# Uneven token chunks in the last output projection of a two-layer hybrid decoder step

## What was changed

The last projection (l = 1) and its normalisation go by chunks of 384, 384 and 288 tokens; the first projection stays at three of 352. The number of steps, matmuls and instructions is the same; their widths follow the chunk. Buffers for the normalisation of layer 1 get a width of 384, at addresses of their own, and the last chunk's per-token statistics use 72 partitions instead of 88. As the pieces of mx_lo stay 352 tokens wide, a step 0 of 384 tokens now waits for the piece of chunk 1 too.

```diff
+PARTS_OUT = (((0, CH), (CH, CH), (2 * CH, CH)), ((0, 384), (384, 384), (768, 288)))
+PART_MAX = 384
...
+        x_res1 = place("x_res1", [P, 2, PART_MAX], Z0 + 10 * ROWS)
+        ln_sq1 = place("ln_sq1", [P, KX, PART_MAX], at["x_res1"])
+        ln_sum1 = place("ln_sum1", [P, 2, PART_MAX], Z0 + 14 * ROWS)
...
+        def size(l, c):
+            return PARTS_OUT[l][c][1]
+
+        def part(l, c):
+
+            return slice(PARTS_OUT[l][c][0], sum(PARTS_OUT[l][c]))
...
-            src = (x["xT"], x1d)[l][:, t, chunk(c)]
-            sp.dma_start(x_res[:, n % 2, :], src).then_inc(xr_in[n % 2], 16)
+            src = (x["xT"], x1d)[l][:, t, part(l, c)]
+            sp.dma_start(x_res[l][:, n % 2, 0:size(l, c)], src).then_inc(xr_in[n % 2], 16)
...
             if l == 1 and t == 0:
-                pe.wait_ge(mxs_ready, HI_BEFORE[1] + KM + c)
-            out = bank(n % 6, n=CH)
+                pe.wait_ge(mxs_ready, HI_BEFORE[1] + KM + min(c + 1, NCH - 1))
+            out = bank(n % 6, n=size(l, c))
...
-                pe.matmul(out, w_hi[:, (u + 1) % 2, kk], mx_hi[:, k, chunk(c)], start=(k == 0), stop=False)
+                pe.matmul(out, w_hi[:, (u + 1) % 2, kk], mx_hi[:, k, part(l, c)], start=(k == 0), stop=False)
...
-            dve.scalar_tensor_tensor(res[:, t, chunk(c)], x_res[:, n % 2, :], ALPHA, bank(n % 6, n=CH),
+            dve.scalar_tensor_tensor(res[:, t, part(l, c)], x_res[l][:, n % 2, 0:size(l, c)], ALPHA, bank(n % 6, n=size(l, c)),
...
+        NT_LAST = size(1, LAST) // 4
...
-                mm = pe.matmul(ps[0:NW, 7, j:j + 1], ln_sum[:, LAST % 2, j * NW:j * NW + NW], ones[:, 0:1],
+                mm = pe.matmul(ps[0:NT_LAST, 7, j:j + 1], ln_sum[1][:, LAST % 2, j * NT_LAST:j * NT_LAST + NT_LAST], ones[:, 0:1],
...
-                    act.activation(ln_sq[:, 4 * h:4 * h + 4, :], half(res, h, c), ACT.Square).then_inc(ln_q, 1)
+                    act.activation(sq[:, 4 * h:4 * h + 4, :], half(res, l, h, c), ACT.Square).then_inc(ln_q, 1)
...
-                store(o["y"][:, :, chunk(c)], res[:, :, chunk(c)])
+                store(o["y"][:, :, part(1, c)], res[:, :, part(1, c)])
```

More of the change, by code:

```diff
@@ L202, in build @@
         sig = place("sig", [P, NCH, CH], Z0 + 14 * ROWS)
[L203 to L206, removed]
+        x_res0 = place("x_res0", [P, 2, CH], Z0 + 10 * ROWS)
+        ln_sq0 = place("ln_sq0", [P, KX, CH], at["x_res0"])
+        ln_sum0 = place("ln_sum0", [P, 2, CH], at["ln_sq0"])
+        assert at["ln_sum0"] <= Z0 + 14 * ROWS
+        x_res1 = place("x_res1", [P, 2, PART_MAX], Z0 + 10 * ROWS)
+        ln_sq1 = place("ln_sq1", [P, KX, PART_MAX], at["x_res1"])
+        ln_sum1 = place("ln_sum1", [P, 2, PART_MAX], Z0 + 14 * ROWS)
+        assert at["ln_sq1"] <= Z0 + 14 * ROWS and at["ln_sum1"] <= Z0 + 15 * ROWS
+        x_res, ln_sq, ln_sum = (x_res0, x_res1), (ln_sq0, ln_sq1), (ln_sum0, ln_sum1)
         cursor[0] = S0
@@ L677, in pe_step @@
             if l == 1 and t == 0:
-                pe.wait_ge(mxs_ready, HI_BEFORE[1] + KM + c)
-            out = bank(n % 6, n=CH)
+                pe.wait_ge(mxs_ready, HI_BEFORE[1] + KM + min(c + 1, NCH - 1))
+            out = bank(n % 6, n=size(l, c))
             for k in range(KM):
                 kk = slice(k * P, k * P + P)
-                pe.matmul(out, w_hi[:, (u + 1) % 2, kk], mx_hi[:, k, chunk(c)], start=(k == 0), stop=False)
-                pe.matmul(out, w_hi[:, (u + 1) % 2, kk], mx_lo[:, k, chunk(c)], start=False, stop=False)
-                mm = pe.matmul(out, w_lo[:, (u + 1) % 2, kk], mx_hi[:, k, chunk(c)], start=False, stop=(k == KM - 1))
+                pe.matmul(out, w_hi[:, (u + 1) % 2, kk], mx_hi[:, k, part(l, c)], start=(k == 0), stop=False)
+                pe.matmul(out, w_hi[:, (u + 1) % 2, kk], mx_lo[:, k, part(l, c)], start=False, stop=False)
+                mm = pe.matmul(out, w_lo[:, (u + 1) % 2, kk], mx_hi[:, k, part(l, c)], start=False, stop=(k == KM - 1))
             mm.then_inc(z_ready, 1)
@@ L694, in dve_step @@
                 dve.wait_ge(z_free, ZI[(l, t, c)])
-                total = ln_sum[:, c % 2, :]
-                first = res[:, 0, chunk(c)] if t == 1 else total
+                total = ln_sum[l][:, c % 2, 0:size(l, c)]
+                first = res[:, 0, part(l, c)] if t == 1 else total
                 if t >= 2:
                     dve.wait_ge(ln_a, (KX - 1) * (NCH * l + c) + t - 1)
-                dve.tensor_tensor(total, first, res[:, t, chunk(c)], ALU.add).then_inc(ln_a, 1)
+                dve.tensor_tensor(total, first, res[:, t, part(l, c)], ALU.add).then_inc(ln_a, 1)
         WARM = 20
@@ L869, in pe_norm @@
                     pe.wait_ge(ln_c, 2 * n)
-                pe.matmul(bank(6, n=CH), ones[:, :], ln_sum[:, c % 2, :], start=True, stop=True).then_inc(ln_s, 1)
+                pe.matmul(bank(6, n=size(l, c)), ones[:, :], ln_sum[l][:, c % 2, 0:size(l, c)], start=True, stop=True).then_inc(ln_s, 1)
             else:
@@ L874, in pe_norm @@
                 pe.wait_ge(ln_t, sums_before(n) + 1)
-                pe.matmul(bank(7, n=CH), ones[:, :], ln_sum[:, c % 2, :], start=True, stop=True).then_inc(ln_v, 1)
+                pe.matmul(bank(7, n=size(l, c)), ones[:, :], ln_sum[l][:, c % 2, 0:size(l, c)], start=True, stop=True).then_inc(ln_v, 1)
         def pe_keep_warm(pe, n):
@@ L880, in pe_keep_warm @@
                 pe.matmul(ps[:, 0, 0:P], ones[:, :], ones[:, :], start=True, stop=True)
+        NT_LAST = size(1, LAST) // 4
         def token_root(a, b):
-            return stat[0:NW, 40 + a:40 + b]
+            return stat[0:NT_LAST, 40 + a:40 + b]
         def pe_token_squares(pe):
@@ L894, in pe_token_squares, with half @@
             for j in range(4):
-                mm = pe.matmul(ps[:, 6, j * NW:j * NW + NW], token_root(j, j + 1).to_broadcast([NW, P]),
-                               ident[0:NW, 0:NW], start=True, stop=True)
+                mm = pe.matmul(ps[:, 6, j * NT_LAST:j * NT_LAST + NT_LAST], token_root(j, j + 1).to_broadcast([NT_LAST, P]),
+                               ident[0:NT_LAST, 0:NT_LAST], start=True, stop=True)
             mm.then_inc(ln_s, 1)
         def wide(ap):
-            return ap.unsqueeze(1).to_broadcast([P, KX // 2, CH])
-        def half(buf, h, c):
-            return buf[:, 4 * h:4 * h + 4, chunk(c)]
+            return ap.unsqueeze(1).to_broadcast([P, KX // 2, ap.shape[-1]])
+        def half(buf, l, h, c):
+            return buf[:, 4 * h:4 * h + 4, part(l, c)]
         def dve_norm_pieces(dve, v, l):
@@ L909, in piece @@
                 h = int(what[-1]) if what[-1] in "01" else 0
-                r = half(res, h, c)
-                root = ln_sq[:, 0, :]
+                r = half(res, l, h, c)
+                sq = ln_sq[l][:, :, 0:size(l, c)]
+                root = sq[:, 0, :]
                 if what.startswith("centre"):
                     dve.wait_ge(ln_s, n + 1)
-                    dve.scalar_tensor_tensor(r, wide(bank(6, n=CH)), -1.0 / D, r, ALU.mult, ALU.add).then_inc(ln_c, 1)
+                    dve.scalar_tensor_tensor(r, wide(bank(6, n=size(l, c))), -1.0 / D, r, ALU.mult, ALU.add).then_inc(ln_c, 1)
                 elif what.startswith("sum"):
@@ L918, in piece @@
                         for a in (4, 2):
-                            v.then(dve.tensor_tensor(ln_sq[:, 0:a, :], ln_sq[:, 0:a, :], ln_sq[:, a:2 * a, :], ALU.add))
-                        dve.tensor_tensor(ln_sum[:, c % 2, :], ln_sq[:, 0, :], ln_sq[:, 1, :], ALU.add).then_inc(ln_t, 1)
+                            v.then(dve.tensor_tensor(sq[:, 0:a, :], sq[:, 0:a, :], sq[:, a:2 * a, :], ALU.add))
+                        dve.tensor_tensor(ln_sum[l][:, c % 2, 0:size(l, c)], sq[:, 0, :], sq[:, 1, :], ALU.add).then_inc(ln_t, 1)
                     else:
@@ L923, in piece @@
                         for a in (2, 1):
-                            v.then(dve.tensor_tensor(ln_sq[:, 4 * h:4 * h + a, :], ln_sq[:, 4 * h:4 * h + a, :],
-                                                     ln_sq[:, 4 * h + a:4 * h + 2 * a, :], ALU.add))
+                            v.then(dve.tensor_tensor(sq[:, 4 * h:4 * h + a, :], sq[:, 4 * h:4 * h + a, :],
+                                                     sq[:, 4 * h + a:4 * h + 2 * a, :], ALU.add))
                         if h:
-                            dve.tensor_tensor(ln_sum[:, c % 2, :], ln_sq[:, 0, :], ln_sq[:, 4, :], ALU.add).then_inc(ln_t, 1)
+                            dve.tensor_tensor(ln_sum[l][:, c % 2, 0:size(l, c)], sq[:, 0, :], sq[:, 4, :], ALU.add).then_inc(ln_t, 1)
                 elif what == "root":
@@ L937, in piece @@
                     for m in (0, 2):
-                        dve.tensor_tensor(res[:, m:m + 2, chunk(c)], res[:, m:m + 2, chunk(c)],
-                                          bank(6, n=CH).unsqueeze(1).to_broadcast([P, 2, CH]), ALU.mult).then_inc(ln_n, 1)
+                        dve.tensor_tensor(res[:, m:m + 2, part(l, c)], res[:, m:m + 2, part(l, c)],
```

(25 more changed lines are left out.)

## What the kernel has to compute

```python
mixed = jnp.concatenate([y_c * jax.nn.silu(g_c), y_d * jax.nn.silu(g_d), y_m * jax.nn.silu(g_m)], axis=-1)
sub = mixed @ w_out                      # (tokens, 1280) @ (1280, 1024)
x = layer_norm(DEEPNORM_ALPHA * x + sub, ln_g[l], ln_b[l])
# layer_norm: mu = mean(x); var = mean((x - mu)**2); (x - mu) * rsqrt(var + eps) * g + b
```

## The kernel as it stood

| | |
|---|---|
| median of three runs | 1410.33 us (1409.92 to 1412.29) |
| the profiled execution | 1412.89 us, span 1411.1 us |
| mean granted clock of TensorE | 0.993 |
| busy: PE / DVE / ACT / POOL | 98% / 57% / 41% / 8% of the span |
| chain that ended last | PE 89%, DVE 6%, ACT 3%, issue 2% |
| lines 682 to 684 (both output projections), in that chain | 5% each |

### Profiler output for the unedited kernel

The page is one execution under the profiler, slowest core; times in us unless marked ns, Lnnn a source line. Parts: engine busy times, 40 slices in busy tenths (PEclk is TensorE's granted clock), DMA queues, the critical chain, the costliest instruction groups (busy, mean ns, idle before and its releaser), DMA issues.

```text
span 1411.1 us, 24496 instructions
## 1 busy us (share of the span) xinstructions
PE 1381.4 (98%) x9830; PEld 1229.5 (87%) x9830; DVE 804.1 (57%) x1509; ACT 582.8 (41%) x1044; POOL 113.3 (8%) x213
## 2 busy tenths in 40 slices
PE   9999999999999999999999999999999999999996
PEld 9988999767667665579998888999999999999996
DVE  4487843174665765555886345324445658545676
ACT  4169511145566564532553233214553125212343
POOL 1000000000001315600002000010000010000000
PEclk9999999999999999999999999999999999999998
DMA  5201132220001036745556110124434030114562
GB/s 212 62 30 46 31 122 90 84 92 14 1 1 64 13 90 208 224 157 180 175 192 252 61 75 31 60 61 67 69 60 113 31 104 32 47 58 155 171 217 96
DMA packets 59298, 135.75 MB, mean 96 GB/s; under 512 B 9001, under 2 KB 37898, under 8 KB 58418
## 3 DMA queue, kind: packets, MB, share of 16 engines
q1 hardware_dynamic: 48882, 112.45, 24.2%
q0 software_dynamic: 10160, 21.56, 6.5%
q10 hardware_dynamic: 144, 0.18, 0.0%
HBM read 120.65 MB, written 13.50 MB: 95 GB/s over the span
## 4 chain that ended last, share of the span: by engine, by line
PE 89%; DVE 6%; ACT 3%; issue 2%; DVEq 0%; ACTq 0%
PE ps L553 14%; PE ps L555 14%; PE ps L554 14%; PE ps L682 5%; PE ps L683 5%; PE ps L684 5%; PE ps L1094 3%; PE ps L1106 2%; PE ps L1135 2%; PE ps L1263 2%; PE ps L3070 1%; PE ps L566 1%; PE ps L1782 1%; PE ps L1840 1%; PE ps L3079 1%
## 5 line engine op out<-in xcount | busy, mean ns | idle before, releaser
L553 PE MATMUL ps<-x_hi,w_hi 128*128 128x352 f32 x1288 | 425.9, 331 | 0.0
L555 PE MATMUL ps<-x_hi,w_lo 128*128 128x352 f32 x1288 | 414.7, 322 | 0.0
L554 PE MATMUL ps<-x_lo,w_hi 128*128 128x352 f32 x1288 | 414.1, 321 | 0.0
L553 PEld LDWEIGHTS ps<-x_hi,w_hi 128*128 128x128 f32 x1288 | 242.5, 188 | 10.0 <-issue 9.5
L554 PEld LDWEIGHTS ps<-x_lo,w_hi 128*128 128x128 f32 x1288 | 243.3, 189 | 1.3 <-issue 1.0
L555 PEld LDWEIGHTS ps<-x_hi,w_lo 128*128 128x128 f32 x1288 | 242.3, 188 | 0.0
L495 ACT ACTIVATE w_hi<-w_raw 128x1024 fp32r<-128x1024 f32 (+1 forms) x105 | 121.2, 1155 | 250.1 <-PE ps L555 136.5
L501 DVE TENSOR_TENSOR w_lo<-w_raw,w_hi 128x1024 fp32r<-128x1024 f32 (+1 forms) x105 | 141.2, 1345 | 63.1 <-ACT w_hi L495 62.5
L682 PE MATMUL ps<-mx_hi,w_hi 128*128 128x352 f32 x480 | 157.5, 328 | 0.3 <-issue 0.2
L683 PE MATMUL ps<-mx_lo,w_hi 128*128 128x352 f32 x480 | 153.8, 320 | 0.0
L684 PE MATMUL ps<-mx_hi,w_lo 128*128 128x352 f32 x480 | 153.8, 320 | 0.0
(11 more groups left out here) (490 smaller groups left out, 1956.8 us busy)
## 6 DMA issues: line engine op xcount, KB each, us to landing
w_raw<-in_w_out SPq DMA_DIRECT2D x48, 640.0 KB, 3.9
w_raw<-in_w_in SPq DMA_DIRECT2D x57, 512.0 KB, 3.6
page<-in_cache_mla SPq DMA_DIRECT2D x128, 128.0 KB, 2.5
kvs<-in_mem_cache SPq DMA_DIRECT2D x16, 512.0 KB, 5.4
x_res<-in_xT SPq DMA_DIRECT2D x24, 176.0 KB, 2.3
x<-x_next POOLq DMA_DIRECT2D x3, 1408.0 KB, 7.2
x_res<-x SPq DMA_DIRECT2D x24, 176.0 KB, 2.4
w_mem<-in_w_mem SPq DMA_DIRECT2D x2, 2048.0 KB, 10.2
```

Of the source, the lines that this page charges most:

```text
L553: pe.matmul(out, w_hi[:, (u + 1) % 2, kk], x_hi[:, k, chunk(c)], start=(k == 0), stop=False)
L554: pe.matmul(out, w_hi[:, (u + 1) % 2, kk], x_lo[:, k, chunk(c)], start=False, stop=False)
L555: mm = pe.matmul(out, w_lo[:, (u + 1) % 2, kk], x_hi[:, k, chunk(c)], start=False, stop=(k == KX - 1))
```

## Timing with the edit

The kernel needs nearly the same time, 0.31% more.

The changed kernel takes 1415.51 us (median of 8 runs, 1414.3 to 1416.7), against 1410.33 us before: ratio 1.0031 (95% interval 1.0022 to 1.0041), so it is slower, by 4.4 us as the ratio goes.

A forecast was written before the change was run, and what follows sets the result against it. It took TensorE (PE) to bound the projection and VectorE its end, with a serial tail of 20.3 us after it. Five terms, +1.0, +6.9, -1.7, -2.9 and -2.2, summed to +1.1 us: 1411.4 us, range 1408.8 to 1415.0.

The forecast's parts named there:

- The wait of step 0 for a second piece of mx_lo: Start of the last projection: step 0 began at 1272.20, but the piece it now needs ends at 1273.20, +1.0 us.
- Sixteen steps of 384 columns: Wide chunks of the last projection: 16 steps, each longer by 32/352 of 4.77 us, +6.9 us.
- Two steps of 288 columns: Last chunk, before the normalisation of chunk 1 begins: two narrower steps, -1.7 us.
- From the split for step 19 to the last sum: Last chunk: PE would save 5.2 us over six steps, but following VectorE the stretch falls only 2.9 us.
- The tail: After the last sum: VectorE's 11.94 us shrink 18%, 2.2 us; unread matmuls return about 0.3 us; in all -2.2 us.
- The strongest way to a slower end: Ahead of the tail: PE idles some 2 us, clock falls, unread matmuls take twice as long, some 1417 us; slower overall 0.25.

## Looking back

### Why the prediction was right on the mechanism and too low in size

The prediction expected 1411.4 us, 1.1 us more than before, in a range of 1408.8 to 1415.0, and gave "the same" 0.67 and slower 0.25. The kernel became slower, by 0.31%. That is 1414.7 us by the paired ratio, just inside the top of the range; the median, 1415.51 us, lies 0.5 us above it. Direction and mechanism were right. The size was not: that the time came out at the edge of the range and not far outside it is owed to the width that the range had on the slower side, and not to the sum.

**The main cause.** With the last chunk cut from 352 to 288 tokens, TensorE's work there shrinks, VectorE's does not, and TensorE ends up waiting for it. VectorE still splits whole weights for each step (1.49 us) and normalises the chunk before, which grew to 384 tokens (reciprocal 2.54 us, two scales of 1.76 us). When its splits in the last chunk were cut to a tenth and that reciprocal to 32 columns, the changed kernel fell to 0.9995 of the time before, from 1.0031; the same cut left the kernel of equal chunks where it was (1.0003). In the traces the cut is worth 4.4 us in the changed kernel: 1.17 us in the projection, where TensorE had waited 0.9 us for a split; 1.97 us in the lag of the last sum (ln_sum, which the mean waits for) behind the projection; and 1.25 us of the tail, from that sum to the end, where TensorE's clock no longer fell. In the kernel before it is worth 0.7 us. The difference, 3.7 us, is as large as the 3.8 us that the two traces lie apart, because all else that the change does cancels out (below).

The prediction named this mechanism: it said that VectorE doesn't let the last chunk run at TensorE's pace. What was off is the sum of its five terms, +1.1 us where the traces show +3.8. The 2.7 us between them, term by term:

- *The wait of step 0 for a second piece of mx_lo, +1.0 us.* Right within 0.1 us: 0.96 us idle, and 1.1 us earlier at the last sum when the wait alone was moved behind most of its step.
- *Sixteen steps of 384 columns, +6.9 us.* Too small by 1.1 us, the largest miss. It scaled the step by columns (32/352 of 4.77 us). A step took 5.27 us, which makes 16 x 0.50 = +8.0 us.
- *Two steps of 288 columns, -1.7 us.* They took 4.00 us each: -1.5 us, a miss of 0.2 us.
- *From the split for step 19 to the last sum, 29.6 to 26.7 us.* It took 1396.42 - 1369.16 = 27.3 us, 0.6 us more. And the split itself came some 0.5 us later than the terms ahead of it make, a thing the prediction had no term for: ScalarE's rounding ahead of it waited for the load of the weights until 1367.85. This load took 5.1 us from the moment when a split freed its buffer; in the kernel before, the same rounding had waited for the matmuls of a step of 4.77 us, not for its load. Holding back the store that ran beside it changed nothing (ratio 1.0030); why the load takes 5.1 us stays open.
- *The tail, -2.2 us.* The size was near (-1.97 us, 0.2 us short), but by luck, as two errors offset each other. Where TensorE's clock stayed up ahead of it, the tail took 17.1 us instead of 20.35 in the kernel before, some 3.2 us less; the fallen clock takes 1.25 us back. Of the 3.2 us, 0.9 us lies in the last small matmuls (2.01 us before, at a clock of 0.50; 1.11 us after, at 1.00), for which the sum had no term either. Its sentence that the unread matmuls would end after the sum of squares, and so hold the tail up, was right: by 0.8 us.

*The strongest way to a slower end* said that TensorE idles 2 us ahead of the tail, the clock falls, and the 5.97 us of unread matmuls (those behind the mean whose output nobody reads) double, at 1417 us. TensorE idled 2.35 us and the clock did fall (0.57 over 3.5 us), but it came back within the unread matmuls, which took 6.89 us. With TensorE kept busy over that gap by more unread matmuls the tail shortened by 1.25 us, and the time stayed slower than before (ratio 1.0025). So it was a part, and no rival to the main cause; it belonged in the sum, as a consequence of VectorE's lag.

What the change gains is real but small: with splits and reciprocal cut in both kernels the tail is 3.0 us shorter (17.13 against 20.11 us), and the projection 3.2 us longer (120.17 against 116.97 us). Of the 3.2 us, 1.1 us is the start wait and 16 x 0.50 - 8 x 0.77 = 1.8 us the matmuls, whose time is not in proportion to their columns. So even without VectorE's lag the change comes out even.

### What to carry to other kernels

Before narrowing the last tile of a pipeline, set beside each engine's time for a step the work that doesn't shrink with it: here the splits of the weights, and the normalisation of the previous tile, which even grew. What the narrow tile gains beyond the next engine's pace is lost, and the wide tiles ahead of it are paid in full. Where the lag leaves TensorE idle it can cost twice: here 1.8 us of lag cost another 1.25 us through the clock.

### What the runs showed of the hardware

- Matmuls of this kind, each with a weight load of its own, came every 0.1333, 0.159 and 0.1756 us at 288, 352 and 384 columns, at a granted clock of 1.00: not in proportion. From 288 to 352 a column costs 0.40 ns, from 352 to 384 some 0.52 ns. The Trainium skill, "TensorE: Matmul & The Clock Gate", section "Wait — 56ns, not 53.3ns?", gives columns divided by 2.4 GHz and 2.5 ns more for matmuls back to back, thus an estimate of 0.1225, 0.1492 and 0.1625 us; the trace, where each matmul has a weight load of its own, lies 10 to 13 ns above it, and the measurement decides.
- At the end of the projection, behind 17 us of matmuls without a wait, 2.35 us without a matmul were enough for the granted clock to fall: 0.57 over the 3.5 us behind it, so for most of them the lower of its two levels (1.2 GHz). With 0.33 us in that place it stayed at 1.00 (2.4 GHz). In the kernel before it fell later: TensorE idled 1.06 us and then 0.56 us ahead of its last two groups of small matmuls (sums of squares and roots by token), and the last group took 2.01 us, at 0.50. In the kernel after, where only the 0.56 us remained, it took 1.11 us at 1.00, for 72 instead of 88 columns.
- VectorE's reciprocal of 384 float32 columns took 2.54 us and of 32 columns 0.34 us, so 6.25 ns a column, where an addition of 288 columns took 0.46 us in all. The Trainium skill, "VectorE: DVE Perf Modes", section "First, the fixed hardware budget", says that the reciprocal runs as an iterated division with a repeat count of 8. The trace shows that it costs several times an addition; it can't show the count.
